# One normalisation beside the last products of a feed-forward block: its sums moved, its tiles spread

## What was changed

The token sums and their turning back stand two steps sooner in TensorE's order, and root, spread and copy move with them. The eight tiles of half 0 were taken two per step in steps 7 to 10 of product 6; now the dictionaries say which tile is scaled and which gets its low part in which step. The squares and their additions stay in steps 3 to 6 of product 5.

```diff
+        NORM_SCALED = {0: (0,), 1: (1,), 2: (2,), 7: (3,), 8: (4, 5), 9: (6, 7)}
+        NORM_LOW = {1: (0,), 2: (1,), 3: (2,), 8: (3,), 9: (4, 5), 10: (6, 7)}
...
 # TensorE, seven_down
-                        if f is ffn1 and (p, t) == (5, 6):
+                        if f is ffn1 and (p, t) == (5, 4):
                             norm_sum(norms[1], 0, 3)
-                        if f is ffn1 and (p, t) == (5, 9):
+                        if f is ffn1 and (p, t) == (5, 7):
                             norm_turn(norms[1], 0, 3)
                         seven_step(f, p, t)
...
 # ScalarE, norm_beside_down (after the rounding of step p, t)
-                if (p, t) == (5, DT - 1):
+                if (p, t) == (5, 8):
                     norm_root(norms[1], 0, 3)
-                if (p, t) == (6, 0):
+                if (p, t) == (5, 9):
                     norm_spread(norms[1], 0)
-                if (p, t) == (6, 2):
+                if (p, t) == (5, 10):
                     norm_copy(norms[1], 0, 3)
-                if p == 6 and t >= 7:
-                    norm_high(norms[1], SHM, 0, 2 * t - 14, 2 * t - 12)
+                if p == 6:
+                    for n in NORM_SCALED.get(t, ()):
+                        norm_high(norms[1], SHM, 0, n, n + 1)
...
 # VectorE, norm_beside_down (after the low part and the evictions of step p, t)
-                if (p, t) == (5, DT - 1):
+                if (p, t) == (5, 8):
                     norm_inverse(norms[1], 0)
-                if p == 6 and t >= 7:
-                    norm_apply(norms[1], SHM, 0, 2 * t - 14, 2 * t - 12)
+                if p == 6:
+                    for n in NORM_LOW.get(t, ()):
+                        norm_low(norms[1], SHM, 0, n)
+                    for n in NORM_SCALED.get(t, ()):
+                        norm_scale(norms[1], 0, n)
```

More of the change, by code:

```diff
@@ L1892, in rms_inverse, with norm_tile @@
                 dve.reciprocal(r.tile[:, 0:r.cols], r.tile[:, 0:r.cols]).then_inc(r.inverse, 1)
-            def norm_apply(nm, shift, hf, n0=0, n1=KD):
[L1897 to L1914, removed]
+            def norm_tile(nm, hf, d):
+                return h_f[:, H_SLOT[d], token_half[hf]] if nm.n == 2 else sq_of(nm, hf, d % 2)
@@ new lines, in norm_order, with norm_scale @@
+            def norm_order(nm):
+                return H_ORDER if nm.n == 2 else range(KD)
+            def norm_scale(nm, hf, n):
+                d = norm_order(nm)[n]
+                if n == 0:
+                    dve.wait_ge(s_rstd, X_COPY(nm, hf))
+                if nm.n == 1 and n >= 2:
+                    dve.wait_ge(nm.h, KD * hf + n - 1)
+                dve.scalar_tensor_tensor(norm_tile(nm, hf, d), xT[:, d, token_half[hf]], amp[:, nm.n, d:d + 1], rstd_of(nm, hf),
+                                         ALU.mult, ALU.mult).then_inc(nm.t, 1)
@@ L1915, in norm_apply, with norm_low @@
+            def norm_low(nm, shift, hf, n):
+                d = norm_order(nm)[n]
+                dve.wait_ge(nm.hi, KD * hf + n + 1)
+                dve.scalar_tensor_tensor(h_lo[:, d, token_half[hf]], norm_tile(nm, hf, d), mod[:, shift, d:d + 1],
+                                         h_hi[:, d, token_half[hf]].bitcast(F32), ALU.add, ALU.subtract).then_inc(nm.h, 1)
+            def norm_apply(nm, shift, hf, n0=0, n1=KD):
+                norm_scale(nm, hf, n0)
                 for n in range(n0, n1):
@@ L1916, in norm_apply @@
                     if n + 1 < n1:
-                        scale(n + 1)
-                    lo(n)
+                        norm_scale(nm, hf, n + 1)
+                    norm_low(nm, shift, hf, n)
             def first_apply():
```

## What the kernel has to compute

```python
def _modulate(x, g, shift, scale):
    return _rms(x, g) * (1 + scale[:, None, :]) + shift[:, None, :]
...
h = _modulate(x, g_norm1[l], sh1, sc1)
x = x + FFN_RES * gt1[:, None, :] * _swiglu(h, ffn1_w_in[l], ffn1_w_out[l])
h = _modulate(x, g_norm_mix[l], shm, scm)
x = x + gtm[:, None, :] * _hybrid_mixer(h, w_in_mix[l], ...)
h = _modulate(x, g_norm2[l], sh2, sc2)
x = x + FFN_RES * gt2[:, None, :] * _swiglu(h, ffn2_w_in[l], ffn2_w_out[l])
```

## Where the time went without the edit

| what | value |
|---|---|
| median of 3 runs | 2054.88 us (2053.96 to 2058.35) |
| the profiled execution: its own time, its span | 2054.49 us, 2052.9 us |
| TensorE, VectorE, ScalarE busy | 97%, 72%, 43% of the span |
| chain that ended last, TensorE's share of the span | 83% |
| VectorE busy, 650 to 660 us and 685 to 690 us | 9.79 of 10.00 us, 4.67 of 5.00 us |
| two evictions of one step in product 6 | 1.40 us |
| TensorE busy, 695 to 700 us and 700 to 705 us | 5.00 us, 1.56 us |
| granted TensorE clock, 700 to 705, 705 to 710, 710 to 720 us | 1.00, 0.52, 0.90 of full speed |

### One profiled run, no edit

How to read it: one execution, slowest core, us unless ns; L and a number is a source line. 1 busy time by engine, 2 the same in 40 slices (tenths; PEclk the granted TensorE clock), 3 DMA queues, 4 the chain that set the end, 5 groups by cost and what they waited for, 6 DMA issues and landing times.

```text
span 2052.9 us, 26312 instructions
## 1 busy us (share of the span) xinstructions
PE 1987.8 (97%) x9657; PEld 1660.5 (81%) x9657; DVE 1478.4 (72%) x2095; ACT 882.1 (43%) x1277; POOL 131.7 (6%) x171
## 2 busy tenths in 40 slices
PE   4999999999999899999999999999999999999999
PEld 4888888888788788888888887887788888887887
DVE  6988888885778777677578578649766666657774
ACT  5433333333445466457456466325333333333443
POOL 6000000001030000000000000000000000010300
PEclk7999999999999999999999999999999999999999
DMA  9355555457993311100110011232223323368942
GB/s 363 106 149 172 156 162 165 144 164 217 303 206 89 123 27 30 34 21 23 32 31 23 21 31 52 93 103 82 91 73 92 88 65 92 92 201 292 208 114 83
DMA packets 199762, 236.91 MB, mean 115 GB/s; under 512 B 7412, under 2 KB 137580, under 8 KB 198892
## 3 DMA queue, kind: packets, MB, share of 16 engines
q1 hardware_dynamic: 169892, 161.55, 25.0%
q0 software_dynamic: 22784, 61.09, 12.3%
q10 hardware_dynamic: 6984, 12.86, 1.9%
HBM read 195.36 MB, written 40.11 MB: 115 GB/s over the span
## 4 chain that ended last, share of the span: by engine, by line
PE 83%; DVE 7%; ACT 3%; DMA 3%; issue 2%; SPq 0%; DVEq 0%; POOL 0%; ACTq 0%
PE ps L846 25%; PE ps L848 25%; PE ps L847 24%; PE ps L1118 2%; DMA ring<-act_rows 1%; PE ps L1063 1%; PE ps L1049 1%; DMA ada_second<-in_w_ada_dram 1%; PE ps L1052 1%; PE ps L1080 1%; PE ps L1079 1%; PE ps L854 1%; DMA x_rows<-in_x_dram 1%; DVE w_lo L2278 1%; PE ps L861 0%
## 5 line engine op out<-in xcount | busy, mean ns | idle before, releaser
L846 PE MATMUL ps<-h_hi,w_hi 128*128 128x512 f32 x720 | 293.6, 408 | 14.7 <-issue 6.5
L848 PE MATMUL ps<-h_hi,w_lo 128*128 128x512 f32 x720 | 286.2, 397 | 0.0
L847 PE MATMUL ps<-h_lo,w_hi 128*128 128x512 f32 x720 | 285.5, 397 | 0.0
L846 PE MATMUL ps<-T_hi,op_hi 128*128 128x512 f32 x640 | 250.0, 391 | 0.0
L848 PE MATMUL ps<-T_hi,op_lo 128*128 128x512 f32 x640 | 249.3, 390 | 0.0
L847 PE MATMUL ps<-T_lo,op_hi 128*128 128x512 f32 x640 | 249.2, 389 | 0.0
L846 PE MATMUL ps<-dop_hi 128*128 128x512 f32 x616 | 242.7, 394 | 5.7 <-DVE dop_lo L2096 5.7
L848 PE MATMUL ps<-dop_hi,dop_lo 128*128 128x512 f32 x616 | 241.1, 391 | 0.0
L847 PE MATMUL ps<-dop_lo,dop_hi 128*128 128x512 f32 x616 | 241.0, 391 | 0.0
L1348 ACT ACTIVATE op_hi<-S_f 128x512 fp32r<-128x512 f32 x160 | 100.8, 632 | 315.2 <-PE ps L848 305.7
L846 PE MATMUL ps<-h_hi,op_hi 128*128 128x512 f32 x480 | 187.7, 391 | 2.1 <-DVE op_lo L2031 2.1
(11 more groups left out here) (322 smaller groups left out, 3555.9 us busy)
## 6 DMA issues: line engine op xcount, KB each, us to landing
ada_ring<-in_w_ada_dram POOLq DMA_DIRECT2D x56, 512.0 KB, 3.8
raw<-in_ffn_w_in_dram SPq DMA_DIRECT2D x44, 512.0 KB, 5.7
raw_odd<-in_ffn_w_in_dram SPq DMA_DIRECT2D x44, 512.0 KB, 5.9
act_rows<-act_out SPq DMA_DIRECT2D x44, 512.0 KB, 3.4
chain<-in_ffn_w_out_dram POOLq DMA_DIRECT2D x30, 512.0 KB, 9.3
raw<-in_w_in_mix_dram SPq DMA_DIRECT2D x29, 512.0 KB, 3.9
chain<-act_rows SPq DMA_DIRECT2D x20, 512.0 KB, 6.2
ring<-in_ffn_w_out_dram SPq DMA_DIRECT2D x20, 512.0 KB, 5.0
```

The costliest lines, as they stand in the source:

```text
L846: pe.matmul(dst, whi, mhi, start=start, stop=False)
L847: pe.matmul(dst, whi, mlo, start=False, stop=False)
L848: return pe.matmul(dst, wlo, mhi, start=False, stop=stop)
```

## Measured

New time over old: 1.0041, so close to no change.

The changed kernel takes 2064.31 us (median of 9 runs, 2060.25 to 2068.11) where the kernel before takes 2055.23 us (9 runs). The ratio is 1.0041 with a 95% interval from 1.0029 to 1.0054; times 2055.23 that is 8.4 us slower (6.0 to 11.1); the two medians are 9.1 us apart, inside that interval. The profiled execution itself took 2064.50 us, with a span of 2062.9 us.

A forecast was written before the change was run, and what follows sets the result against it. TensorE was taken to bound this stretch, without a gap until its 5.24 us wait at the mixer. 4.4 us (sums) plus 4.5 (tiles) plus 0 to 2.5 (low clock) gave about 10 us slower, 2065.0 us, range 2059.0 to 2069.0.

The forecast's parts named there:

- The early sums: Sums in product 5, two steps sooner: TensorE reaches them at 650.8, additions end at 655.18, so it stands 4.4 us.
- low clock: After the wait at the sums: a granted clock like the 0.52 seen after an idle 5.24 us, adding up to 2.5 us.
- The step that carried it: At the sums: the last addition of squares ends at 655.18, its place in VectorE's order unchanged.
- The spread tiles: Last product, steps 0 to 2: rounding, subtracting, scaling, high part chain 3.7 or 4.4 us against 2.7, falling 4.4 us behind.
- The evictions: Last product, after steps 0 to 2: at 2.6 us with the subtraction, they hardly recover the 4.4 us.
- Steps 8 and 9: Last product: they chain about 5.1 and 5.8 us instead of 4.3; the lead hides 5.9, so TensorE waits in steps 9 and 10.
- empty the first bank of the mixer: At the mixer's first product: VectorE empties the bank it writes about 4.5 us later, because of the tiles.
- The strongest way to the other side: Mixer's start: freed VectorE removes the 5.24 us gap and 2.5 us of low clock, about 2051.6 us; chance of faster 0.05.
- the middle of the forecast: Whole kernel: about 10 us slower, 2065.0 us; chance of slower 0.87.
- the tiles' term: The 4.5 us by which VectorE empties the mixer's first bank later.

## Afterwards

### Why the prediction was right

The main cause of the slower time is that TensorE reached the sums over the partitions before VectorE had added up the squares. It waited 4.05 us there, and the sums and the next nine products ran at half clock, 2.75 us more: 6.8 of the 10.0 us that the changed kernel loses up to the mixer's first product. With this part of the change alone the kernel was 6.2 us slower (2.9 to 9.2; 4.5 by the medians). The other 3.3 us came from the spread tiles, through the order of ScalarE's work (below); with the tiles spread alone the timed runs do not resolve a cost, 1.2 us (-1.6 to 4.3).

Point by point:

- The early sums were said to cost a wait of 4.4 us and 0 to 2.5 us of low clock. The wait was 4.05 us of the matmul (4.48 of the weight load ahead of it), and the clock did fall, which cost 2.75 us, a little above the top of that range. The step that carried it held: the place of the last addition in VectorE's order had not changed, so its end did not move either (13.80 us after ScalarE's first square before, 13.78 in the changed kernel), and moving the reader earlier only moved it in front of its data.
- The spread tiles were said to make steps 0 to 2 fall 4.4 us behind TensorE. Rounding began at 672.32 in step 0 and at 684.55 in step 3: 12.23 us for three steps, against 3 x 2.72 = 8.16 of TensorE, so 4.1 behind.
- The evictions were said hardly to make that good. From step 4 to 7 the subtractions came at 688.83 and 696.19, 7.36 us for three steps, which made good 0.8 us. The forecast's 2.6 us a step added up durations; operations of VectorE that stand in a row start about 0.08 us before the one ahead has ended (an operation from 688.75 that lasts 1.22 us is followed at 689.89), so a step took 2.45.
- Steps 8 and 9 were said to chain 5.1 and 5.8 us; they took 4.95 and 5.61. TensorE waited in steps 9 and 10, as forecast: 1.54 and 3.01 us of weight loads.
- VectorE was to empty the first bank of the mixer 4.5 us later through the tiles. This term was too large: 10.0 us in all less 6.7 with the sums alone leaves 3.3, and with the tiles alone the trace had 2.7. TensorE's loads did wait 4.55 us in steps 9 and 10, but the wait ahead of the mixer was 1.10 us shorter than before (4.53 against 5.63 of the load): from the subtraction of step 10 to the first eviction VectorE took 7.59 us instead of 9.41, with two scalings fewer between them.
- The strongest way to the other side was that the spread tiles free VectorE at the end, so that the wait of 5.24 us ahead of the mixer's first product vanishes with its slow products, 7.7 us in all. The matmul still waited 4.14 us there. But the price of that side was not far off: with the sums where they cost nothing, and the high part of each tile moved behind the rounding of the next step, the wait shrank to 0.63 us of the weight load and the kernel was 5.3 us faster than the one before (2.3 to 8.4). The spread tiles failed by one place in ScalarE's order, not by the work they put on VectorE.

That the middle of the forecast, 10 us, came so close to the 10.0 of the trace is in part luck: the tiles' term was 1.2 us too large, and the low clock cost 2.75 us where the middle had about 1.1. The interval of the timed difference (6.0 to 11.1) is too wide to show such errors.

Why one place matters: TensorE frees an operand buffer every 2.7 us, and ScalarE may then round the next operands. Put behind a high part that waits for VectorE's scaling, which waits for VectorE's subtraction, which waits for the rounding before it, each rounding hangs on the one before instead of on TensorE, a ring of 3.5 to 5.6 us. The Trainium skill (PSUM — Partial Sum Buffer, "Engine vs sequencer instructions") says that the queues of ScalarE, VectorE and GpSimd are strictly first in, first out. The traces agree: in the changed kernel the rounding of step 10 began at 709.22, behind two high parts that started at 707.93, though TensorE was done with step 6, which frees its buffer, before 700 and had begun step 9 at 705.96; with the sums back in their old place and the high parts put behind the rounding, the roundings of steps 8 to 10 each started when TensorE was done with the step four before.

### What to carry to other kernels

Before a reader is moved earlier, look up when its last writer ends and whether anything in the change moves that writer; if not, the reader only waits in a new place, and a wait of TensorE can cost again in slow products. When work is slipped in beside a pipeline, put the part that depends on the other engine's current step behind the engine's own next hand-over, not ahead of it; here a lead of four steps hid that mistake up to step 8 and not in steps 9 and 10.

### What the runs showed of the hardware that was not expected

The same wait was not always followed by the same clock. Ahead of the last step of the last product (step 10) TensorE's loads stood 3.01 us in the changed kernel and 2.99 us with the spread tiles alone (the sums in their old place), each time behind twelve products at full clock and a shorter wait ahead of them (1.54 and 1.07 us); after the first the products ran at full clock (granted 1.00 from 710 to 715 us), after the second the first of them at half (granted 0.68 from 705 to 710 us). What decided it stays open. After the next wait of that second kernel, 2.95 us, the first products were slow too (0.66 from 710 to 715 us). After the waits of 4.05 us and more in the stretches shown here the first products were slow each time. The Trainium skill (TensorE: Matmul & The Clock Gate, "Part 1: The HAM clock gate") says that the gate ahead of this clock has two states, half and full rate. The rows agree: products of 512 columns that follow each other start 0.43 or 0.23 us apart, but for the first after a wait, after the sums or after their turning back, and the one in which the level changes.
